# New attention order and transposed expert products in a hybrid decoder layer

## What was changed

In the experts gate and up weights become the stationary operand, a 128x128 piece at a time, and the tokens' transposes the moving one, so that h comes out transposed; TH, its copy and their semaphores go. In attention the value sums use two PSUM banks in turn in place of four, and the ring of the jobs has six in place of four. The order of the jobs changes: the maxima of a group and the transposes that bring them to the scores ("fin", "Xm") are asked for earlier, the norm jobs stand ahead of the last maxima and Xc behind them, and other jobs are put between a maximum and its use.

```diff
 def spread(body, filler):
-        if x[0] == "S" and x == score_jobs(*x[1:4])[0]:
-            need = ("Xm",) + x[1:4]
+        for ahead, kind in ((1, "Xm"), (2, "fin")):
+            soon = [y for y in body[k:] if y[0] == "S"][ahead:ahead + 1]
+            if x[0] != "S" or not soon or soon[0] != score_jobs(*soon[0][1:4])[0]:
+                continue
+            need = (kind,) + soon[0][1:4]
...
     def probs(t):
-        return [("norm", t, 0), ("norm", t, 1), ("Xc", t, 0), ("Xc", t, 1), ("cv", t)]
+        return [("Xc", t, 0), ("Xc", t, 1), ("cv", t)]
+
+    def norms(t):
+        return [("norm", t, 0), ("norm", t, 1)]
...
     def window(t):
-        return ([("Xb", t)] + largest(t, 0, 0) + largest(t, 0, 1) + [("Xm", t, 0, 0), ("Xm", t, 0, 1)])
+        a, b = largest(t, 0, 0), largest(t, 0, 1)
+        return [("Xb", t)] + a + b[:1] + [("Xm", t, 0, 0)] + b[1:] + [("Xm", t, 0, 1)]
...
-        filler = []
-        rows = largest(t, 1, 0)
+        a, b = largest(t, 1, 0), max_jobs(t, 1, 1)
         if more:
-            filler += rows[:2] + first(t + 1) + rows[2:] + probs(t + 1)
+            q, c = first(t + 1)[:4], first(t + 1)[4:]
+            filler = a[:2] + q[:2] + a[2:4] + q[2:] + a[4:] + c[:1] + b[:1] + [("Xm", t, 1, 0)] + c[1:]
+            filler += b[1:4] + norms(t + 1) + b[4:] + probs(t + 1) + [("fin", t, 1, 1), ("blocks", t + 1)]
+            filler += [("Xm", t, 1, 1)] + window(t + 1)
         else:
-            filler += rows
-        filler += [("Xm", t, 1, 0)] + largest(t, 1, 1)
-        if more:
-            filler += [("blocks", t + 1)]
-        filler += [("Xm", t, 1, 1)]
-        if more:
-            filler += window(t + 1)
+            filler = a + b[:2] + [("Xm", t, 1, 0)] + b[2:] + [("fin", t, 1, 1), ("Xm", t, 1, 1)]
...
 def attend(nc, K):
-    RING = 4
+    RING, BANKS = 4, 6
...
-        X = [ps(f"X{i}", [P, 4, P]) for i in range(4)]
-        O = [[ps(f"O{b}{g}", [P, 512]) for g in range(NKV)] for b in range(2)]
+        X = [ps(f"X{i}", [P, 4, P]) for i in range(BANKS)]
+        O = [ps(f"O{i}", [P, 512]) for i in range(2)]
...
-                if n >= 4:
-                    read(pe, JOBS[n - 4])
+                if n >= BANKS:
+                    read(pe, JOBS[n - BANKS])
...
-                if st == every[0] and t:
-                    pe.wait_ge(s_out, out_of[(t - 1, br, g)] + 1)
+                n = out_of[(t, br, g)]
+                if st == every[0] and n >= 2:
+                    pe.wait_ge(s_out, n - 1)
...
 def experts(nc, K):
-                        for k in range(KD):
-                            last = nc.tensor.matmul(G[:, :], xT[:, k, :], wg[par][:, k, :],
-                                                    start=(k == 0), stop=(k == KD - 1))
+                        for f in range(KF):
+                            for k in range(KD):
+                                last = nc.tensor.matmul(G[:, f, :], wg[par][:, k, ts(f, P)], xT[:, k, :],
+                                                        start=(k == 0), stop=(k == KD - 1))
                         last.then_inc(s_g, 1)
...
                         pe.wait_ge(s_xg, g * 16 + 32)
                         transpose_x()
+                        pe.wait_ge(s_wd[par], ep * 16 + 16)
                         pe.wait_ge(s_h, g + 2)
-                        for k in range(KF):
-                            last = nc.tensor.transpose(TH[:, k, :], h[:, ts(k, P)], K.ident[:, :])
-                        last.then_inc(s_th, 1)
-                        pe.wait_ge(s_wd[par], ep * 16 + 16)
-                        pe.wait_ge(s_hT, g + 1)
                         pe.wait_ge(s_ye, g * 2 + 2)
...
-                act.wait_ge(s_th, g + 1)
-                nc.scalar.copy(hT[:, :, :], TH[:, :, :]).then_inc(s_hT, 1)
...
-                nc.vector.tensor_tensor(h[:, :], U[:, :], sg[:, :], ALU.mult).then_inc(s_h, 1)
+                nc.vector.tensor_tensor(hT[:, :, :], U[:, :, :], sg[:, :, :], ALU.mult).then_inc(s_h, 1)
```

More of the change, by code:

```diff
@@ L705, in window @@
     def window(t):
-        return ([("Xb", t)] + largest(t, 0, 0) + largest(t, 0, 1) + [("Xm", t, 0, 0), ("Xm", t, 0, 1)])
-    seq = first(0) + probs(0) + [("blocks", 0)] + window(0)
+        a, b = largest(t, 0, 0), largest(t, 0, 1)
+        return [("Xb", t)] + a + b[:1] + [("Xm", t, 0, 0)] + b[1:] + [("Xm", t, 0, 1)]
+    seq = first(0) + norms(0) + probs(0) + [("blocks", 0)] + window(0)
     for t in range(NT):
@@ L817, in bank @@
         def bank(st):
-            return X[job_of[st] % 4]
+            return X[job_of[st] % BANKS]
         def filled(eng, st):
@@ L988, in values @@
                 read(pe, st)
-                if st == every[0] and t:
-                    pe.wait_ge(s_out, out_of[(t - 1, br, g)] + 1)
+                n = out_of[(t, br, g)]
+                if st == every[0] and n >= 2:
+                    pe.wait_ge(s_out, n - 1)
                 v = K.vsel[:, c, g, :] if br else K.vwin[:, tile_at(t) + c, g, :]
-                last = nc.tensor.matmul(O[br][g][0:HD + 1, :], v, PT[:, exp_of[st] % RING, :],
+                last = nc.tensor.matmul(O[n % 2][0:HD + 1, :], v, PT[:, exp_of[st] % RING, :],
                                         start=st == every[0], stop=st == every[-1])
@@ L1013, in _ @@
                     nc.scalar.copy(oc[n % 2][:, :, :].rearrange("p h q -> p (h q)"),
-                                   O[br][g][0:HD + 1, :]).then_inc(s_out, 1)
+                                   O[n % 2][0:HD + 1, :]).then_inc(s_out, 1)
                 if st not in job_of or ON_DVE[job_of[st]]:
@@ L1707, in experts @@
         cur = sb("idx_now", [P, 1], U32)
-        sg, h, hT, y = sb("silu", [P, FF]), sb("h_rows", [P, FF]), sb("hT", [P, KF, P]), sb("y_rows", [P, D])
-        G, U = ps("G", [P, FF]), ps("U", [P, FF])
+        sg, hT, y = sb("siluT", [P, KF, P]), sb("hT", [P, KF, P]), sb("y_rows", [P, D])
+        G, U = ps("GT", [P, KF, P]), ps("UT", [P, KF, P])
         T = [ps(f"T{i}", [P, 4, P]) for i in range(2)]
-        TH = ps("TH", [P, KF, P])
         Y = [ps(f"Y{i}", [P, 512]) for i in range(2)]
@@ L1716, in experts @@
         s_g, s_u, s_sg, s_h = S("gate_psum"), S("up_psum"), S("silu"), S("h")
-        s_th, s_hT, s_dn, s_ye, s_ys = S("hT_psum"), S("hT"), S("down_psum"), S("y_rows"), S("y_stored")
+        s_dn, s_ye, s_ys = S("down_psum"), S("y_rows"), S("y_stored")
         c_x = [S(f"none{i}") for i in range(5)]
@@ L1772, in _ @@
                         pe.wait_ge(s_h, g + 1)
-                        for k in range(KD):
-                            last = nc.tensor.matmul(G[:, :], xT[:, k, :], wg[par][:, k, :],
-                                                    start=(k == 0), stop=(k == KD - 1))
+                        for f in range(KF):
+                            for k in range(KD):
+                                last = nc.tensor.matmul(G[:, f, :], wg[par][:, k, ts(f, P)], xT[:, k, :],
+                                                        start=(k == 0), stop=(k == KD - 1))
                         last.then_inc(s_g, 1)
-                        for k in range(KD):
-                            last = nc.tensor.matmul(U[:, :], xT[:, k, :], wu[par][:, k, :],
-                                                    start=(k == 0), stop=(k == KD - 1))
+                        for f in range(KF):
+                            for k in range(KD):
+                                last = nc.tensor.matmul(U[:, f, :], wu[par][:, k, ts(f, P)], xT[:, k, :],
+                                                        start=(k == 0), stop=(k == KD - 1))
                         last.then_inc(s_u, 1)
@@ L1804, in _ @@
                 act.wait_ge(s_g, g + 1)
-                nc.scalar.activation(sg[:, :], G[:, :], ACT.Silu).then_inc(s_sg, 1)
+                nc.scalar.activation(sg[:, :, :], G[:, :, :], ACT.Silu).then_inc(s_sg, 1)
                 act.wait_ge(s_tx, g * 2 + 3)
                 nc.scalar.copy(xT[:, 0:4, :], T[0][:, :, :]).then_inc(s_xT, 1)
-                act.wait_ge(s_th, g + 1)
-                nc.scalar.copy(hT[:, :, :], TH[:, :, :]).then_inc(s_hT, 1)
                 act.wait_ge(s_ys, g * 16 + 16)
@@ L1815, in _ @@
             act.wait_ge(s_ys, n * 16 + 16)
-            nc.scalar.copy(sg[:, 0:1], y[:, 0:1])
+            nc.scalar.copy(sg[:, 0, 0:1], y[:, 0:1])
         @block.vector
```

## The program it belongs to

```python
h = rmsnorm(x); z = h @ w_in                       # q (8 heads x 64), K/V groups (2), gates, conv input
# attention: three branches per tile of 128 queries
pc = masked_softmax(q @ kc.T * scale - alibi)      # 127 compressed keys
imp = pc @ overlap; idx = top_k(imp + forced, 8)   # choice of 64-key blocks
ps = masked_softmax(q @ ks[idx].T ...)             # selected blocks
pw = masked_softmax(q @ kw[window 512].T ...)      # sliding window
attn = g0 * (pc @ vc) + g1 * (ps @ vs) + g2 * (pw @ vw)
x = x + (sigmoid(gA) * (attn @ w_a) + sigmoid(gC) * conformer(z)) @ w_out
# experts: top-1 group of 4, top-2 of its 8 experts; token lists padded to blocks of 128
for tok, w, e in blocks:                           # MOE_BLOCK = 128, 32 experts, D = 1024, FF = 512
    xb = h2[tok]
    y = (silu(xb @ w_g[e]) * (xb @ w_u[e])) @ w_d[e]
x = x + scatter(y * w)
x = x + sigmoid(rmsnorm(x) @ w_pg + b) * (p @ w_p)
```

## Baseline

| | |
|---|---|
| time, median of 3 | 4264.14 us (4258.54 to 4264.44) |
| the profiled execution | 4267.13 us, its span 4265.5 us |
| mean granted TensorE clock | 0.954 |
| TensorE busy | 3868.2 us, 91% |
| VectorE busy | 1665.7 us, 39% |
| ScalarE busy | 951.4 us, 22% |
| expert products Y, G, U busy | 333.9, 331.9, 330.4 us, 752 passes each |
| transposes of h busy | 30.8 us, 188 passes |

### One profiled run, no edit

How to read it: one execution, slowest core, us unless ns; L and a number is a source line. 1 busy time by engine, 2 the same in 40 slices (tenths; PEclk the granted TensorE clock), 3 DMA queues, 4 the chain that set the end, 5 groups by cost and what they waited for, 6 DMA issues and landing times. The chain is left out here.

```text
span 4265.5 us, 37623 instructions
## 1 busy us (share of the span) xinstructions
PE 3868.2 (91%) x12197; PEld 1961.5 (46%) x12199; DVE 1665.7 (39%) x4259; ACT 951.4 (22%) x1831; POOL 420.5 (10%) x594
## 2 busy tenths in 40 slices
PE   6999978999999986499999999949999999998999
PEld 3555545555555553244444444434444444443444
DVE  1111125454555553877667767540000000000344
ACT  1211123443444442001101111101111111111232
POOL 1111132111121210000000000000000000000211
PEclk9999987998999998799999999969999999999999
DMA  3111115000000002211111111148635557666332
GB/s 136 49 52 44 40 41 202 6 11 6 6 11 11 11 8 106 71 34 42 50 36 43 48 46 34 41 153 328 253 135 219 185 201 280 226 220 229 106 124 93
DMA packets 171688, 419.77 MB, mean 98 GB/s; under 512 B 11701, under 2 KB 32185, under 8 KB 171608
## 3 DMA queue, kind: packets, MB, share of 16 engines
q1 hardware_dynamic: 138608, 309.87, 20.5%
q10 hardware_dynamic: 20200, 62.61, 3.8%
q0 software_dynamic: 12800, 46.27, 3.1%
HBM read 330.71 MB, written 88.01 MB: 98 GB/s over the span
## 5 line engine op out<-in xcount | busy, mean ns | idle before, releaser
L1446 DVE SCALAR_TENSOR_TENSOR d_conv_acc<-d_conv_in,d_conv_tapsT,d_conv_acc 128x128 f32<-128x128 f32 x2040 | 541.0, 345 | 0.0
L459 PE MATMUL a_Z<-w_proj,a_hT 128*128 128x512 f32 (+1 forms) x1280 | 506.8, 557 | 0.7 <-ACT a_hT L336 0.7
L1349 PE MATMUL d_G<-w_merge,d_hT 128*128 128x512 f32 x1024 | 448.9, 597 | 5.4 <-DMA d_hT<-hT_d 5.4
L1792 PE MATMUL e_Y<-w_down,e_hT 128*128 128x512 f32 x752 | 333.9, 597 | 33.9 <-issue 33.9
L459 PEld LDWEIGHTS a_Z<-w_proj,a_hT 128*128 128x128 f32 x1280 | 243.2, 191 | 253.5 <-issue 238.6
L1774 PE MATMUL e_G<-w_gate,e_xT 128*128 128x512 f32 x752 | 331.9, 594 | 0.9 <-DVE e_xT L1823 0.9
L1778 PE MATMUL e_U<-w_up,e_xT 128*128 128x512 f32 x752 | 330.4, 592 | 0.0
L1055 ACT ACTIVATE b_pT_ring<-b_X 128x512 f32<-128x512 f32 x412 | 244.7, 598 | 325.3 <-PE b_X L977 242.8
L1349 PEld LDWEIGHTS d_G<-w_merge,d_hT 128*128 128x128 f32 x1024 | 194.0, 192 | 237.9 <-issue 237.9
L992 PE MATMUL b_O<-b_pT_ring,vsel 128*65 128x512 f32 x544 | 278.9, 607 | 1.4 <-ACT b_pT_ring L1055 1.4
L1827 DVE TENSOR_TENSOR e_h_rows<-e_U,e_silu 128x512 f32<-128x512 f32 x47 | 32.5, 692 | 618.8 <-PE e_U L1778 618.8
(11 more groups left out here) (348 smaller groups left out, 4531.3 us busy)
## 6 DMA issues: line engine op xcount, KB each, us to landing
w_gate<-in_w_exp_gate SPq DMA_DIRECT2D x32, 2048.0 KB, 10.6
w_up<-in_w_exp_up SPq DMA_DIRECT2D x32, 2048.0 KB, 15.6
w_down<-in_w_exp_down SPq DMA_DIRECT2D x32, 2048.0 KB, 21.1
y_d<-e_y_rows ACTq DMA_DIRECT2D x47, 512.0 KB, 8.3
y_d<-zero_row SPq DMA_DIRECT2D x1, 16384.0 KB, 53.5
w_proj<-in_w_in SPq DMA_DIRECT2D x4, 2048.0 KB, 14.9
a_x_rows<-in_x SPq DMA_DIRECT2D x16, 512.0 KB
hT_d<-a_hT SPq DMA_DIRECT2D x16, 512.0 KB, 2.6
```

The costliest lines, as they stand in the source:

```text
L459: last = nc.tensor.matmul(Z[n][:, 0:m], hT[:, k, :], w[:, k, o:o + m], start=(k == 0), stop=(k == KD - 1))
L1349: last = nc.tensor.matmul(G[b][:, :], hT[:, k, :], K.wm[half][:, k, ts(b, HALF)], start=(k == 0), stop=(k == KD - 1))
L1446: ins = nc.vector.scalar_tensor_tensor(acc[:, k, :], src, cwT[:, k, t:t + 1], acc[:, k, :], ALU.mult, ALU.add)
L1792: last = nc.tensor.matmul(Y[b][:, :], hT[:, k, :], wd[par][:, k, ts(b, 512)], start=(k == 0), stop=(k == KF - 1))
```

## A guess before measuring

The prediction took the kernel to be bound by TensorE, busy for 91% of the span where the change acts. Less 47 us for the experts and 35 us for attention: 4264 - 47 - 35 = 4182 us, range 4140 to 4225 us.

## Measured

Run time went down by 3.2%.

The changed kernel takes 4128.28 us (4127.22 to 4129.11) against 4264.23 us: 136 us less, ratio 0.9684 with the interval 0.9667 to 0.9701. The forecast was 4182 us, with 4140 to 4225 us as the range.

What follows compares the result with a forecast made beforehand.

Steps and rivals of the forecast that it cites:

- The experts: Expert blocks: net 0.8 to 1.4 us less per block, times 47 blocks, 38 to 65 us, say 47.
- a pass of 128 columns with its own float32 weight load: Expert gate and up products: load and multiplication tie at 107 ns; with friction 107 to 112 ns a pass.
- The feared other side: Expert products: load and pass don't overlap, 184 ns a pass, about 8.4 us more per block, 4620 us; slower overall 0.09.
- Removing the transpose of h and its copy: Expert blocks: the time from TH's start to Y's, 1.38 us, all on TensorE's path, goes.
- Attention: Attention stage: no work added or removed, waits shrink; 35 us expected, perhaps more through the clock.
- there might be more if fewer gaps keep the granted clock up: Attention: granted clock 0.9 early in the stage; fewer gaps may keep it up, perhaps more than 35 us.
- The waits of attention: TensorE in attention: most of the 30.6 us wait for normalised compressed probabilities goes by the new order, 11.2 us partly.
- The 11.2 us before the scores: Attention scores: these waits stand behind reads of a ring now six deep, so they should partly go.
- The ring: Attention job ring, now six deep: should partly remove the 11.2 us of waits before the scores.
- Two output banks suffice: Attention value sums: two output banks are enough, as a bank is copied out long before its next turn.

## Looking back

### Why the prediction was wrong, point by point

The main cause of the outcome is attention: its stage fell from 1032.1 to 936.3 us, 96 of the 136 us. Two things did it. In the early tiles the probabilities are now normalised early enough, which takes away gaps of 2.5 to 3.3 us on TensorE and with them a stretch of 10 to 14 us at half clock behind each. With this move alone the stage took 986.5 us. And a ring of six PSUM banks takes away waits for banks: the changed kernel with its ring cut back to four took 995.6 us for the stage. Against the forecast of 4182 us, attention gave 61 us more and the stages before and after it about 6 us, and the experts 8 to 10 us less.

**The experts, forecast at 38 to 65 us, likeliest 47: right in its mechanism, at the low end of its range.** The forecast said that a pass of 128 columns with its own float32 weight load costs 107 to 112 ns, since load and multiplication tie. It measured 111.6 ns (7.14 us for 64), the dear end of that, and with the experts changed alone the kernel took 4223.6 us against 4262.4, 39 us less. The Trainium skill, "TensorE: Matmul & The Clock Gate", section "LDWEIGHTS (loading the stationary operand)", puts a load of 128 columns at 128/1.2 ns, that is 107 ns; the router product of the kernel before shows 107 ns per pass of 36 columns, in agreement. The same page of the Trainium skill, section "Step-by-step: what each phase is for", says that the next weights load while the present pass runs, and 111.6 ns agrees with that too. The feared other side, load and pass one after the other at 184 ns, did not occur.

**Removing the transpose of h and its copy, 1.38 us per block, all on the path: right.** The down product now starts 1.02 us after the token transposes, without a gap, and the 1.38 us are gone. Less 0.54 us for the slower products this leaves 0.8 us per block: a block takes 22.28 us, it took 23.07.

**Attention, forecast at 35 us: the failed step.** This term was mis-sized; it measured 96 us. What had no price is the clock. The forecast said that there might be more if fewer gaps keep the granted clock up and put 0 us for it, though the trace showed 0.93 from tile 1 to tile 7, 71 us at half clock. That clock is 1.00 now. With the jobs that normalise the compressed probabilities moved early and nothing else changed, the clock was 1.00, these tiles took 459.6 us in place of 505.4, and the kernel 4218.0 us against 4265.2. That the gaps cause the low clock there is shown by filling them: with 24 transposes, whose result is overwritten, ahead of the wait in tiles 1 to 6 the clock was 1.00 and the kernel took 4239.3 us against 4262.4. The Trainium skill, same page, section "HAM oscillation — how this bites in real kernels", describes waits for DMA of about 3 to 5 us within a kernel, each of which throttles TensorE again; here waits of 2.5 to 3.3 us for VectorE did it. The six of tiles 1 to 6 cost about twice as much in clock (35 us) as in waiting (17.3 us together).

**The waits of attention, forecast to shrink by 35 of 42 us: the size nearly right, the way there partly by luck.** TensorE's idle time in the stage fell by 37 us (83.7 to 46.4). But the forecast gave most of this to the new order, which took the wait for the probabilities from 30.6 to 2.7 us. With the new order and a ring of four, that wait fell to 2.8 us as well, and the idle time stayed at 80.8 us, since waits for banks came in its place. What that order gave with four banks, 40 us of the stage, is clock: 56 us at half clock where it was 142, by windows of 1 us. It took the ring of six to turn the shorter waits into less idle time. The 11.2 us before the scores were misread too. They are no waits for a bank: the first score job of a group waits for ScalarE's copy of the maxima, which is its own operand. With the banks alone 8.1 us of it stayed under that name, and 10.0 us (4.6 before) stand there without a named cause; with the new order and four banks it is gone, since other jobs stand between the two.

**The ring, forecast as part of 11 us: too small.** It depends on the order. In the old order six banks and two outputs give 29 us (4233.6 against 4262.4). In the new order a ring cut back to four costs about 60 us (4189.5 us against 4128.3), for there scores and maxima wait for the engine that reads the bank four jobs back: from tile 7 to its end the stage took 497 us with the new order and four banks, 491 before, and 456 with both. Alone the order saves 32 us and the banks 29 us of the kernel's time, 61 together (40 and 32 us of the stage, 72 together); both at once give 96 us of the stage.

**Two output banks suffice: borne out.** With the ring at four in both, the stage took 995.6 us with two output banks and 992.2 us with four.

What stays open: about 8 of the 96 us are in neither the idle time (37 us) nor half of the time at low clock (about 51 us, by windows of 1 us over the stage: 142 us at half clock before, 41 after). The ring's part holds more of them: from a ring of four to one of six the stage lost 59 us, of which 35 are idle time and 11 half of the time at low clock, and 14 are open. Gaps shorter than a modelled end of a matmul don't show as idle and may hold them; no run shows it. Early normalisation together with a ring of six, without the rest of the new order, wasn't tried; with a ring of four the rest of the order costs 6 us of the stage (992.2 against 986.5).

### What to carry to other kernels

Price a wait of TensorE twice: once by its length, and once by the granted clock of the windows behind it, where 2 x (1 - clock) x length is the time at half speed and half of that may come back with the gap. Before judging the order of the jobs in a ring, see in the waits whether a job waits for its operand or for the reader of its bank; the first asks for another order, the second for depth, and the two can be worth more together than the sum of each alone, as here (96 us of the stage against 72). A product whose stationary operand can be the weights, so that the result comes out as the next one needs it, saves the transpose. Here that cost 4% on the products (111.6 ns in place of 107 for 128 columns), with a moving operand of 128 columns and a weight load that takes as long.

### What was not expected of the hardware

A gap of 2.51 us (ahead of 789.06 in the kernel before) was enough for the clock: the windows from 788 to 803 us show 0.54, after 1.00 from 780 to 786. It came back after some 10 to 14 us of work at half clock. But the length of a gap doesn't decide it alone. With the new order and four banks TensorE waits longer than that between the first q transposes of tiles 9 and 10, and keeps its clock:

```profile
1286.81 0.50 PE L979 MATMUL b_X<-b_q_high_twice,keyA 128*128 128x512 f32 x1 [2.79 <-DVE b_max_sel L1153]
```
```profile
1284.00:1287.00 3.00, 0.20 (x2) 0.19 (x2) 2.93 (x5) 0.35 (x1) 1.40 (x1) 1.00 0.00 0
1287.00:1300.00 13.00, 12.67 (x59) 7.27 (x59) 7.88 (x25) 5.23 (x9) 0.00 (x0) 1.00 0.00 1
```

In the kernel before, the stretch from 826 us on came behind waits of only 1.1 and 0.7 us. What else decides stays open.

Work whose result nobody reads holds the clock as well as real work: 24 transposes of 128 columns in the gap kept it at 1.00.
